# Moving the decay mask from a product to a sum, and PE work ahead of two waits, in a gated DeltaNet layer

## Chip, cores and metric

One Trainium2 chip, all eight cores of it, one launch. Core c computes the 64 tokens from 64c to 64c+63 of a sequence of 512, and for that the state of all tokens before them. The metric is the device time of the slowest core in microseconds (us), median of several runs. PE is the matrix engine (TensorE), DVE is VectorE, ACT is ScalarE, POOL is GpSimd, SP is the engine whose queue issues the DMAs.

## What is computed

One layer: a gated DeltaNet mixer, then a SwiGLU block, each behind an RMSNorm. The change touches the RMSNorm's sums, the gates and the decay matrix.

```python
def rmsnorm(x, w):
    y = x * lax.rsqrt(jnp.mean(x * x, axis=-1, keepdims=True) + EPS)
    return y * w
...
# gated_delta_rule_chunked, per head, chunks of tokens; gc is the running sum of the log decay g
decay = jnp.exp(jnp.where(incl, gc[..., :, None] - gc[..., None, :], -jnp.inf))
L = jnp.where(strict, jnp.einsum('bnhid,bnhjd->bnhij', k_beta, kc) * decay, 0.0)
...
sol = lax.linalg.triangular_solve(L + eye, rhs, left_side=True, lower=True, unit_diagonal=True)
```

The kernel uses chunks of 128 tokens (NT = 4 of them), so that the decay matrix of one head is four 128x128 tiles: exp(gc_i - gc_j) for j before i, zero elsewhere.

## The kernel before

**Weights.** Keys and values need a projection in split precision: POOL splits each weight unit (128x512) into a high part `whi` (a CAST, L659) and a low part `wlo` (a subtraction with two inputs from SBUF, L661), in a ring of four units. PE then makes three matmuls of 512 columns for each "K/V step" (L700): low x high, high x low, high x high. A K/V tile has eight steps, k = 0 to 7, two units. A "q step" (L712) is one plain fp32 matmul of 512 columns and shows as two records.

**The start.** PE's order is written out by hand: the first K/V tile (eight steps); the gates' projection (L778); `SOON` = 2 steps of the second K/V tile; the sum of squares of x over the features (L787 to L791), which waits until DVE has added the eight squared tiles (`xsq`, L1398 and L1400); steps up to `LATER` = 5; the turn of the gates into tokens by gates (L801), which waits for ACT's `rs_col`, made from the sum of squares; the last three steps; `Q_SUMS` = 1 q step; the running sums of the log decay (L812, L813), which wait for DVE's gate arithmetic (L1425 to L1444); q steps up to `Q_TURN` = 3; the transposition of the sums (L819); the rest of q; half a K/V tile; the keys' turn and products (L768, L762); the rest of that tile; a second q tile; then L911, which turns the matrix that DVE has built from keys and decay.

The transposed sums (`gc_rows`) go to DRAM and come back copied to every partition as `dcmat`, 128 x (2 heads x 4 chunks x 128), by two DMAs of SP's queue. For the first head pair DVE works on them, for the other seven POOL does.

**A head pair's decay matrix.** `exponents` (L504 to L512) waits for the rows, copies the own tokens' part into `qhat`, and makes min(gc_i - gc_j, 0) with eight TENSOR_SCALARs of 128x128, each with its per-partition gc_j. ACT's `decay` (L1203 to L1209) takes Exp, one instruction of 128x512 per head. `mask_decay` (L514 to L518) multiplies by the table `STRICT` of zeros and ones, one instruction of 128x512 per head, and signals `dc_done`; DVE's `times_decay` (L1488) waits for that.

**Head pairs 0 to 7.** For each pair g the triangular system is inverted by levels: 14 "halves" (7 levels x 2 heads, n = 0 to 13). Half n on PE: one K/V step of the next pair, a wait for `pmat` (DVE, L1605: PSUM times a table, one per half) and for `yr_copied` of the half two before, matmuls L934 and L941 (L941 alone in n = 12, 13), and for pairs 1 to 7 one hop of the previous pair's state chain. ACT copies the result back (L1275, two CASTs per half). Beside it DVE has the convolution taps: `va` (values, halves 2 to 9) and `kf` (next keys, halves 10 to 13), both L1466: a SCALAR_TENSOR_TENSOR of 128x512 with two inputs from SBUF. ACT's `decay` for the next pair stands in halves 7 and 8 (`DECAY_HALF` = 7), the table load for Silu behind half 9, the values' Silu behind halves 10 and 11.

POOL's queue in order, for pair g: units 0, 1, 2; then `exponents(g)`; unit 3; `mask_decay(g)`, which waits for ACT; units 4, 5; and `decayed_keys(g-1)` (L646, two instructions). It works one pair ahead of PE's halves.

Of the kernel before, what the change touches and what calls it, by code (L numbers as in the profile page):

```python
# [26 lines left out]
ALU = mybir.AluOpType  # L27
ACT = mybir.ActivationFunctionType
# [6 lines left out]
NT = T // P  # L35
# [20 lines left out]

IDENT, INCL, STRICT, PAIR = range(4)
LEVEL0 = 4
# [4 lines left out]

K_G, K_GC, K_NEG_EGC, K_DEC, K_EGL, K_BETA = range(6)


# [68 lines left out]
HOP_HALF = dict(zip(HOPS[:-1], list(range(10)) + [HALVES - 1]))  # L135
DECAY_HALF = 7
TAP_HALVES = (3, 4, 5, 6, 8, 9)
SILU_HALF = 9
SILU_HALF_LAST = 7

SOON, LATER = 2, 5
Y_CUT = COLS * 5 // 8
Q_SUMS, Q_TURN = 1, 3
X_TILES = (1, 1, 2, 2, 2)
# [6 lines left out]
def shape_constants():  # L151
    i = np.arange(P)
    row, col = i[:, None], i[None, :]
    eye = (row == col).astype(np.float32)
    tabs = [eye, (row <= col).astype(np.float32), (row < col).astype(np.float32),
            eye - ((col == row + 1) & (row % 2 == 0)).astype(np.float32)]
    for lv in LEVELS:
        b = 1 << (lv - 1)
        off = (row // (2 * b) == col // (2 * b)) & ((row // b) % 2 == 1) & ((col // b) % 2 == 0)
        tabs.append(eye - off.astype(np.float32))  # L160
    return np.ascontiguousarray(np.stack(tabs, 1).astype(np.float32).reshape(P, NCONST * P))


def build(nc, x_tiles, x_own, columns, ba_cols, kv_tiles, wide_tiles, out_tiles, ffn_tiles, down_tiles, fin_w, consts, out, decay_rows):
    with ExitStack() as ctx:
        def sem(name):
            return ctx.enter_context(nc.semaphore(name))
# [282 lines left out]
        kdec_done = sem("kdec_done")  # L450
        dc_done = sem("dc_done")
        dg_done = sem("dg_done")
# [49 lines left out]

        def exponents(engine, ops, g):

            engine.wait_ge(rows_in, 16 * (g + 1))
            ops.tensor_copy(qhat[g % 3][:, :, :], dcmat[:, :, NT - 1, last_own]).then_inc(qrow_copied, 1)  # L506
            engine.wait_ge(qrow_copied, g + 1)
            for a in range(2):
                for t in range(NT):
                    op = ops.tensor_scalar(dcmat[:, a, t, :], dcmat[:, a, t, :], gates[:, K_GC, 2 * g + a, t:t + 1], 0.0,  # L510
                                           ALU.subtract, ALU.min)
                op.then_inc(arg_done, 1)  # L512

        def mask_decay(engine, ops, g):  # L514

            for a in range(2):
                engine.wait_ge(dexp_done, g * 2 + a + 1)
                ops.tensor_tensor(dcmat[:, a, :, :], dcmat[:, a, :, :], over_tiles(STRICT), ALU.mult).then_inc(dc_done, 1)  # L518

# [114 lines left out]
        def _(pool):  # L634
# [17 lines left out]
            for m in range(1, GROUPS * UNITS_GROUP):  # L652
# [11 lines left out]
                if g > 0 and part == 2:  # L664
                    exponents(pool, nc.gpsimd, g)
                elif g > 0 and part == 3:
                    mask_decay(pool, nc.gpsimd, g)
                elif g > 0 and part == UNITS_GROUP - 1:
                    decayed_keys(g - 1)
# [456 lines left out]
        def _(act):  # L1126
# [75 lines left out]

            def decay(g, a):  # L1203

                if a == 0:
                    act.wait_ge(qrow_copied, g + 1)
                    nc.scalar.activation(qhat[g % 3][:, :, :], qhat[g % 3][:, :, :], ACT.Exp).then_inc(egrow_done, 1)
                act.wait_ge(arg_done, g * 2 + a + 1)
                nc.scalar.activation(dcmat[:, a, :, :], dcmat[:, a, :, :], ACT.Exp).then_inc(dexp_done, 1)  # L1209

# [9 lines left out]
            evac_q(0)  # L1220
            take_keys(0)
            for a in range(2):
                decay(0, a)
            key_length(0)
# [23 lines left out]
            def delta_rule(g):  # L1248
# [19 lines left out]
                for n in range(HALVES):  # L1268
# [8 lines left out]
                    for kind, t in HOP_HALF:  # L1277
                        if g > 0 and kind == "z" and HOP_HALF[kind, t] == n:
                            hop(g - 1, kind, t)
                    if DECAY_HALF <= n < DECAY_HALF + 2 and not is_last:  # L1280
                        decay(g + 1, n - DECAY_HALF)
                    since = n - (SILU_HALF_LAST if is_last else SILU_HALF)
# [96 lines left out]
        def _(dve):  # L1379
# [32 lines left out]
            def evac_kv(g, u):  # L1412
# [4 lines left out]
                else:  # L1417
# [33 lines left out]
            nc.vector.tensor_tensor(gl_gc[:, :], bank[5][:, HEADS * NT:2 * HEADS * NT], flat[K_GC],  # L1451
                                    ALU.subtract).then_inc(gate_dve, 1)
            evac_kv(0, 1)
            dve.wait_ge(gate_act, 7)
            dve.wait_ge(gate_dve, 9)

# [31 lines left out]
            def times_decay(g):  # L1488

                dve.wait_ge(kk_done, g + 1)  # L1490
                dve.wait_ge(c_chain, g * 3 + 2)
                for a in range(2):
                    dve.wait_ge(dc_done, g * 2 + a + 1)
                    for t in range(NT):
                        op = nc.vector.scalar_tensor_tensor(out=amat[:, a, t, :], in0=b4[4][:, t, :], scalar=cc[:, g, a, t:t + 1],
                                                            in1=dcmat[:, a, t, :], op0=ALU.mult, op1=ALU.mult)
                    op.then_inc(a_chain, 1)
# [8 lines left out]
            for j in range(CONV - 1, -1, -1):  # L1506
                convolve_k(0, j)
            exponents(dve, nc.vector, 0)
            column_factors(0)
            dve.wait_ge(const_in, 16)  # L1510
            mask_decay(dve, nc.vector, 0)
            times_decay(0)
# [247 lines left out]
```

## Time and profile before

| | |
|---|---|
| runs | 495.69 us median of 3 (495.66 to 497.88) |
| profiled execution | 497.66 us, its span 495.9 us on the slowest core, core 5 |
| spans of the eight cores | 480.4 to 495.9 us |
| PE busy | 467.8 us (94% of the span) |
| DVE, ACT, POOL busy | 305.0, 257.9, 190.7 us |
| granted PE clock, cores 5 and 2 | 0.977 and 0.981 of full; the others 0.995 to 1.000 |

PE is busy in nearly the whole span, so time is gained where PE waits or runs at the lower clock. "Granted clock" is 1.00 at 2.4 GHz and 0.50 at 1.2 GHz. In the rows, times are in us from the span's start unless marked ns.

### The profile page before, as it was taken

How to read it: one execution, taken by the hardware profiler on the slowest of the kernel's cores; microseconds unless marked ns; L12 is line 12 of the kernel's file. 1: busy time of each engine (PE TensorE's matmuls, PEld its weight loads, DVE VectorE, ACT ScalarE, POOL GpSimd, SP SyncE). 2: the span in 40 equal slices, each digit the busy share in tenths (PEclk: the TensorE clock that was granted, in tenths of full speed). 3: DMA queues.
4: the chain of work that ended last, by engine and by line, in shares of the span. 5: the costliest groups of instructions: out<-in, count | busy, mean ns of one | idle time of the engine just before them, and what ended most of it. 6: DMA issues, size and time to landing. Idle time of an engine off the chain costs nothing.

```text
span 495.9 us, 7830 instructions; the slowest of 8 cores (480.4 to 495.9 us)
## 1 busy us (share of the span) xinstructions
PE 467.8 (94%) x2887; PEld 353.4 (71%) x2887; DVE 305.0 (61%) x637; ACT 257.9 (52%) x615; POOL 190.7 (38%) x195
## 2 busy tenths in 40 slices
PE   1969999999999999999999999999999999899996
PEld 0655676688978997897889789789977776333432
DVE  1954569635896884988588698878968755100000
ACT  3613435972586577458646845865775572120111
POOL 1631103933784377178337817844740100000000
PEclk9977999999999998999899999999999999999999
DMA  7980795398031112012111101101044949999960
GB/s 185 355 297 5 237 389 222 126 367 329 29 107 44 42 44 73 26 30 86 44 44 44 57 34 43 40 1 44 0 170 164 362 176 301 325 330 342 370 282 21
DMA packets 10485, 76.71 MB, mean 155 GB/s; under 512 B 1168, under 2 KB 1616, under 8 KB 6992
## 3 DMA queue, kind: packets, MB, share of 16 engines
q1 hardware_dynamic: 10448, 76.22, 43.6%
q8 instruction: 23, 0.38, 0.3%
q14 instruction: 14, 0.11, 0.1%
HBM read 75.92 MB, written 0.29 MB: 154 GB/s over the span
## 4 chain that ended last, share of the span: by engine, by line
PE 82%; DVE 9%; issue 5%; DMA 2%; SPq 1%; ACT 1%; DVEq 0%; ACTq 0%
PE bank L700 23%; PE bank L941 9%; PE bank L1082 8%; PE bank L934 7%; PE bank L1103 4%; PE bank L750 3%; PE bank L735 3%; PE bank L712 3%; PE bank L968 3%; DVE kf L1466 2%; PE bank L859 2%; DMA xt<-in_x_tiles 2%; PE bank L866 2%; PE bank L838 2%; DVE pmat L1605 2%
## 5 line engine op out<-in xcount | busy, mean ns | idle before, releaser
L1275 ACT CAST yr<-bank 128x512 fp32r<-128x512 f32 (+1 forms) x224 | 106.7, 532 | 81.7 <-PE bank L941 81.6
L700 PE MATMUL bank<-h_hi,wlo 128*128 128x512 f32 x192 | 89.0, 464 | 11.1 <-DVE wlo L1388 10.3
L941 PE MATMUL bank<-yr,pmat 128*128 128x256 f32 (+1 forms) x448 | 75.3, 291 | 6.6 <-DVE pmat L1605 5.9
L1605 DVE TENSOR_TENSOR pmat<-bank,cst 128x512 fp32r<-128x512 f32 x112 | 76.2, 682 | 6.6 <-PE bank L941 5.3
L700 PE MATMUL bank<-h_hi,whi 128*128 128x512 f32 x192 | 78.5, 409 | 0.0
L700 PE MATMUL bank<-h_lo,whi 128*128 128x512 f32 x192 | 78.2, 407 | 0.0
L941 PEld LDWEIGHTS bank<-yr,pmat 128*128 128x128 f32 x448 | 60.0, 191 | 13.5 <-DVE pmat L1605 12.6
L934 PEld LDWEIGHTS bank<-pmat,yr 128*128 128x128 f32 x384 | 55.4, 189 | 15.8 <-DVE pmat L1605 5.0
L659 POOL CAST whi<-wraw 128x512 fp32r<-128x512 f32 x47 | 36.5, 777 | 77.1 <-PE bank L700 55.3
L661 POOL TENSOR_TENSOR wlo<-wraw,whi 128x512 fp32r<-128x512 f32 x47 | 63.5, 1352 | 3.8
L934 PE MATMUL bank<-pmat,yr 128*128 128x128 f32 x384 | 56.1, 268 | 0.0
L700 PEld LDWEIGHTS bank<-h_hi,wlo 128*128 128x128 f32 x192 | 38.1, 198 | 19.2 <-issue 12.3
L510 POOL TENSOR_SCALAR dcmat<-dcmat,gates 128x128 f32<-128x128 f32 x56 | 46.7, 849 | 0.7
L700 PEld LDWEIGHTS bank<-h_hi,whi 128*128 128x128 f32 x192 | 37.9, 197 | 8.8
L700 PEld LDWEIGHTS bank<-h_lo,whi 128*128 128x128 f32 x192 | 38.4, 200 | 4.2 <-issue 0.2
L1466 DVE SCALAR_TENSOR_TENSOR va<-raw,cols,va 128x512 f32<-128x512 f32 x48 | 37.0, 771 | 0.0
L1419 DVE TENSOR_TENSOR raw<-bank,rs_row 128x512 f32<-128x512 f32 x24 | 16.5, 688 | 31.3 <-PE bank L700 28.8
L1466 DVE SCALAR_TENSOR_TENSOR kf<-raw,cols,kf 128x512 f32<-128x512 f32 x24 | 33.9, 1412 | 0.1
L646 POOL TENSOR_TENSOR kdec<-ktok,cd 128x512 f32<-128x512 f32 x16 | 22.1, 1403 | 29.7 <-PE bank L866 29.7
L506 POOL COPY qhat<-dcmat 128x128 f32<-128x128 f32 x7 | 2.3, 322 | 76.4 <-DMA dcmat<-decay_rows 76.4
L1694 DVE TENSOR_TENSOR acts<-bank,sg 128x256 f32<-128x256 f32 (+1 forms) x6 | 2.4, 402 | 44.5 <-ACT sg L1359 44.5
L518 POOL TENSOR_TENSOR dcmat<-dcmat,cst 128x512 f32<-128x512 f32 x14 | 21.1, 1505 | 17.9 <-ACT dcmat L1209 17.9
(217 smaller groups left out, 746.2 us busy)
## 6 DMA issues: line engine op xcount, KB each, us to landing
big<-in_wide_tiles SPq DMA_DIRECT2D x6, 2048.0 KB, 17.5
wraw<-in_kv_tiles SPq DMA_DIRECT2D x23, 512.0 KB, 4.1
late<-in_ffn_tiles SPq DMA_DIRECT2D x5, 2048.0 KB, 13.8
big<-in_out_tiles SPq DMA_DIRECT2D x4, 2048.0 KB, 18.6
big<-in_ffn_tiles SPq DMA_DIRECT2D x4, 2048.0 KB, 14.9
late<-in_down_tiles SPq DMA_DIRECT2D x3, 2048.0 KB, 19.1
dcmat<-decay_rows SPq DMA_DIRECT2D x8, 512.0 KB, 3.9
last<-in_ffn_tiles SPq DMA_DIRECT2D x2, 2048.0 KB, 16.6
```

What stands on the lines that cost most here:

```text
L510: op = ops.tensor_scalar(dcmat[:, a, t, :], dcmat[:, a, t, :], gates[:, K_GC, 2 * g + a, t:t + 1], 0.0, ALU.subtract, ALU.min)
L518: ops.tensor_tensor(dcmat[:, a, :, :], dcmat[:, a, :, :], over_tiles(STRICT), ALU.mult).then_inc(dc_done, 1)
L646: nc.gpsimd.tensor_tensor(kdec[:, a, :, :], ktok[:, :, :], per_token(cd[:, g, a, :]), ALU.mult).then_inc(kdec_done, 1)
L659: nc.gpsimd.tensor_copy(whi[slot][:, :, :], src).then_inc(hi_ready, 1)
L661: nc.gpsimd.tensor_tensor(wlo[slot][:, :, :], src, whi[slot][:, :, :].bitcast(F32), ALU.subtract).then_inc(lo_ready, 1)
L700: mm = nc.tensor.matmul(bank[stream_bank(st)][:, :], w[m % RING][:, k % HALF, :], r[:, k, :], start=(k == 0 and j == 0), stop=(k == KD - 1 ...
L934: mm = nc.tensor.matmul(b4[a][:, t, :], yr[:, a, t, 1, :], pmat[:, a, t, :], start=True, stop=True)
L941: mm = nc.tensor.matmul(dst, pmat[:, a, t, :], src, start=True, stop=True)
L1082: mm = nc.tensor.matmul(bank[c % 3][j * OWN:(j + 1) * OWN, 0:width], h2[:, k % HALF, k // HALF, :], slot[:, k, cols], start=(n == 0), stop ...
L1275: op = nc.scalar.copy(yr[:, a, 2 * hf:2 * hf + 2, lo_half:hi_half, :], pair[:, :, lo_half:hi_half, :])
L1466: nc.vector.scalar_tensor_tensor(out=acc, in0=src, scalar=tap, in1=acc, op0=ALU.mult, op1=ALU.add).then_inc(done if j == 0 else step, 1)
L1605: nc.vector.tensor_tensor(pmat[:, a, :, :], b4[a][:, :, :], over_tiles(LEVEL0 + i), ALU.mult).then_inc(pm_done, 1)
```

## The change

The table `STRICT` (1 and 0) becomes `UNSEEN` (0 and -1e30), added ahead of Exp; the subtraction of gc_j moves into Exp as its per-partition bias, for which DVE makes -gc once (over `K_G`, no longer needed then). A bias belongs to one chunk, so that Exp is now eight instructions of 128x128 per pair, two behind each of the halves 6 to 9. `mask_decay` and its wait go. On PE `SOON`, `LATER`, `Q_SUMS`, `Q_TURN` become 5, 8, 3, 4: five steps instead of two ahead of the sum of squares, the other three ahead of the gates' turn, three q steps instead of one ahead of the running sums and one more (two before) ahead of their transposition.

```diff
-IDENT, INCL, STRICT, PAIR = range(4)
+IDENT, INCL, UNSEEN, PAIR = range(4)
+K_NEG_GC = K_G
+NEVER = -1e30
-DECAY_HALF = 7
+DECAY_HALF = 6
+DECAY_TILES = 2
-SOON, LATER = 2, 5
+SOON, LATER = 5, 8
-Q_SUMS, Q_TURN = 1, 3
+Q_SUMS, Q_TURN = 3, 4
-    tabs = [eye, (row <= col).astype(np.float32), (row < col).astype(np.float32),
+    tabs = [eye, (row <= col).astype(np.float32), np.where(row < col, 0, NEVER).astype(np.float32),
...
-        def exponents(engine, ops, g):
+        def mask_rows(engine, ops, g):
             engine.wait_ge(rows_in, 16 * (g + 1))
             ops.tensor_copy(qhat[g % 3][:, :, :], dcmat[:, :, NT - 1, last_own]).then_inc(qrow_copied, 1)
             engine.wait_ge(qrow_copied, g + 1)
             for a in range(2):
-                for t in range(NT):
-                    op = ops.tensor_scalar(dcmat[:, a, t, :], dcmat[:, a, t, :], gates[:, K_GC, 2 * g + a, t:t + 1], 0.0,
-                                           ALU.subtract, ALU.min)
-                op.then_inc(arg_done, 1)
-        def mask_decay(engine, ops, g):
-            for a in range(2):
-                engine.wait_ge(dexp_done, g * 2 + a + 1)
-                ops.tensor_tensor(dcmat[:, a, :, :], dcmat[:, a, :, :], over_tiles(STRICT), ALU.mult).then_inc(dc_done, 1)
+                ops.tensor_tensor(dcmat[:, a, :, :], dcmat[:, a, :, :], over_tiles(UNSEEN), ALU.add).then_inc(arg_done, 1)
...
                 if g > 0 and part == 2:
-                    exponents(pool, nc.gpsimd, g)
-                elif g > 0 and part == 3:
-                    mask_decay(pool, nc.gpsimd, g)
+                    mask_rows(pool, nc.gpsimd, g)
...
-            def decay(g, a):
-                if a == 0:
+            def decay(g, a, first):
+                if a == 0 and first == 0:
...
-                nc.scalar.activation(dcmat[:, a, :, :], dcmat[:, a, :, :], ACT.Exp).then_inc(dexp_done, 1)
+                for t in range(first, first + DECAY_TILES):
+                    op = nc.scalar.activation(dcmat[:, a, t, :], dcmat[:, a, t, :], ACT.Exp, bias=gates[:, K_NEG_GC, 2 * g + a, t:t + 1])
+                if first + DECAY_TILES == NT:
+                    op.then_inc(dexp_done, 1)
...
-                    if DECAY_HALF <= n < DECAY_HALF + 2 and not is_last:
-                        decay(g + 1, n - DECAY_HALF)
+                    part = n - DECAY_HALF
+                    if 0 <= part < 2 * NT // DECAY_TILES and not is_last:
+                        decay(g + 1, part * DECAY_TILES // NT, part * DECAY_TILES % NT)
...
+            nc.vector.tensor_scalar(flat[K_NEG_GC], flat[K_GC], -1.0, None, ALU.mult).then_inc(gate_dve, 1)
...
-                    dve.wait_ge(dc_done, g * 2 + a + 1)
+                    dve.wait_ge(dexp_done, g * 2 + a + 1)
...
-            exponents(dve, nc.vector, 0)
+            dve.wait_ge(const_in, 16)
+            mask_rows(dve, nc.vector, 0)
             column_factors(0)
-            dve.wait_ge(const_in, 16)
-            mask_decay(dve, nc.vector, 0)
```

## Rows read from the trace of the kernel before

**Rows 1.** The cores' spans and mean granted clock.

```profile
core 0: 480.4 us, clock 1.000
...
core 2: 493.3 us, clock 0.981
...
core 5: 495.9 us, clock 0.977
```

**Rows 2.** Waits of PE on core 5, the whole span: total, times, longest.

```profile
PE bank L941 <- DVE pmat L1605: 5.9, 6, 1.0
...
PE bank L787 <- DVE xsq L1400: 4.0, 1, 4.0
```

**Rows 3.** Waits of PE on core 2, the same view.

```profile
PE bank L787 <- DVE xsq L1400: 2.8, 1, 2.8
```

**Rows 4.** PE's timeline on core 5 (start, us, instruction, idle before it).

```profile
23.14 0.40 PE L700 MATMUL bank<-h_hi,wlo 128*128 128x512 f32 x1
...
24.30 0.39 PE L700 MATMUL bank<-h_hi,whi 128*128 128x512 f32 x1
28.69 1.13 PE L787 MATMUL bank<-xsq,ones 128*128 128x512 f32 x2 [4.01 <-DVE xsq L1400]
...
41.42 1.91 PE L712 MATMUL bank<-big,h_own 128*128 128x512 f32 x2
```

**Rows 5.** PE's timeline on core 0, the same work.

```profile
23.86 1.02 PE L787 MATMUL bank<-xsq,ones 128*128 128x512 f32 x2
...
31.27 1.02 PE L712 MATMUL bank<-big,h_own 128*128 128x512 f32 x2
```

**Rows 6.** Busy time by stretch on core 5; the clock is the third number from the end.

```profile
30.00:33.00 3.00, 3.00 (x14) 2.68 (x15) 0.60 (x6) 1.39 (x5) 0.00 (x0) 0.50 0.93 325
43.60:47.00 3.40, 3.40 (x12) 1.65 (x11) 2.67 (x7) 1.81 (x5) 0.04 (x1) 1.00 0.03 2
190.30:193.60 3.30, 3.30 (x14) 2.50 (x14) 0.15 (x1) 2.45 (x4) 2.88 (x3) 0.50 0.27 102
256.00:271.50 15.50, 15.50 (x111) 14.40 (x110) 12.97 (x28) 9.84 (x21) 11.36 (x13) 1.00 0.10 38
```

**Rows 7.** DVE's timeline on core 5: the gates, and behind the first decay rows' landing.

```profile
37.52 0.29 DVE L1425 TENSOR_TENSOR gate_in<-bank,rs_col 128x128 f32<-128x128 f32 x1 [3.75 <-PE bank L801]
...
39.45 0.27 DVE L1444 SCALAR_TENSOR_TENSOR gates<-sp__133,ealog 128x64 f32<-128x64 f32 x1
...
55.91 1.66 DVE L510 TENSOR_SCALAR dcmat<-dcmat,gates 128x128 f32<-128x128 f32 x8
...
58.18 1.29 DVE L518 TENSOR_TENSOR dcmat<-dcmat,cst 128x512 f32<-128x512 f32 x2
...
64.23 0.69 DVE L1605 TENSOR_TENSOR pmat<-bank,cst 128x512 fp32r<-128x512 f32 x1 [0.90 <-PE bank L911]
```

**Rows 8.** Line 1466 on core 5: duration in ns, least, median, most.

```profile
L1466 DVE SCALAR_TENSOR_TENSOR va<-raw,cols,va x48: 734/744/1197, 74.4 to 397.9; 128x512 f32<-128x512 f32 x48
L1466 DVE SCALAR_TENSOR_TENSOR kf<-raw,cols,kf x24: 751/1658/1867, 45.8 to 362.9; 128x512 f32<-128x512 f32 x24
```

**Rows 9.** POOL's timeline on core 5, halves 2 to 11 of one pair.

```profile
257.44 6.75 POOL L510 TENSOR_SCALAR dcmat<-dcmat,gates 128x128 f32<-128x128 f32 x8
...
268.56 1.29 POOL L518 TENSOR_TENSOR dcmat<-dcmat,cst 128x512 f32<-128x512 f32 x1 [2.33 <-ACT dcmat L1209]
...
272.98 1.29 POOL L661 TENSOR_TENSOR wlo<-wraw,whi 128x512 fp32r<-128x512 f32 x1
```

**Rows 10.** PE's timeline on core 5, half 13 of the same pair.

```profile
277.85 0.66 PE L941 MATMUL bank<-yr,pmat 128*128 128x128 f32 x4 [0.97 <-DVE pmat L1605]
```

**Rows 11.** ACT's timeline on core 5, same pair and the one before.

```profile
244.04 2.18 ACT L1317 ACTIVATE vn<-bank,nk 128x128 f32<-128x128 f32 x8 [1.37 <-PE bank L977]
...
269.69 0.65 ACT L1209 ACTIVATE dcmat<-dcmat 128x512 f32<-128x512 f32 x1
...
272.37 1.28 ACT L1284 ACT_TABLE_LOAD   x1
```

More of the change, by code:

```diff
@@ L450, in build @@
         kdec_done = sem("kdec_done")
-        dc_done = sem("dc_done")
         dg_done = sem("dg_done")
@@ L1221, in _ @@
             take_keys(0)
+            act.wait_ge(gate_dve, 10)
             for a in range(2):
-                decay(0, a)
+                for first in range(0, NT, DECAY_TILES):
+                    decay(0, a, first)
             key_length(0)
@@ L1452, in _ @@
                                     ALU.subtract).then_inc(gate_dve, 1)
+            nc.vector.tensor_scalar(flat[K_NEG_GC], flat[K_GC], -1.0, None, ALU.mult).then_inc(gate_dve, 1)
             evac_kv(0, 1)
             dve.wait_ge(gate_act, 7)
-            dve.wait_ge(gate_dve, 9)
+            dve.wait_ge(gate_dve, 10)
             def convolve(g, j, tile, acc, first_st, step, done, per_round, at):
```

## The prediction

> **What bounds the kernel now.** I read the cores first, because the metric is the slowest one. Core 5 sets it; it and core 2 are some 13 us behind core 0, and they alone have a clock near 0.98 [rows 1]. Then I read PE's waits. PE is busy nearly always, and core 5 has two waits that this change can reach: 4.0 us once, ahead of the sum of squares, for DVE's last addition, and six times about 1.0 us for a late `pmat` [rows 2]. Core 2 has the first one too, at 2.8 us [rows 3]; core 0's sum of squares starts with no wait before it [rows 5].
>
> Then the clock. Behind its 4.0 us wait core 5 runs at 0.50, that is 1.2 GHz, and is back at 2.4 GHz at 43.6 us at the latest [rows 6]. So the wait costs twice: its own length, and a stretch at half speed. Core 0 needs 7.4 us from the start of the sum of squares to its first q step (23.86 to 31.27) [rows 5]; core 5 needs 12.7 us (28.69 to 41.42) for the same instructions [rows 4]. A fall of the clock is not confined to this place: core 5 is at 0.50 from 190.3 to 193.6 us too [rows 6], in a pair where nothing but the 1.0 us wait of half 13 comes before it.
>
> **Part 1, the order on PE.** At 2.4 GHz six K/V matmuls start within 1.16 us, 0.23 us apart [rows 4], so a step of three is 0.70 us and the three steps that move ahead of the sum of squares are 2.1 us. They need a unit that POOL has split by then (its second pair of units is for steps 4 to 7 of this tile), and I find PE waiting for no unit near it in core 5 [rows 2]. They fill 2.1 us of the 4.0 us, which leaves 1.9 us of wait: the sum of squares itself starts at 28.69 as before, since DVE's and ACT's work ahead of it isn't touched. Core 2's wait falls to 0.7 us, and on core 0, which has none, the steps only change places: 0 there.
>
> What follows depends on the clock, and I weigh two outcomes. If the 1.9 us wait (with the narrow matmuls of the sums behind it) lets the clock fall as the 2.8 and 4.0 us waits did, the slow stretch stays about as long in us and only the filled 2.1 us are gained. If the clock holds, the path from the sum of squares to the first q step is core 0's 7.4 us less the 2.1 us already done, 5.3 us, where core 5 takes 12.7: 7.4 us gained; and the first q step's two records span 1.02 us, not 1.91 [rows 4, 5], another 0.9 us: 8.3 us in all. The evidence leans to the fall: the only sums of squares with a wait before them were followed by it, both times, and a single 1.0 us wait was enough at 190 us. I take 2.1 us.
>
> The gates: `LATER` = 8 puts three steps between sum of squares and L801 as before, so L801 waits no more than now. Between L801 and the running sums stand three q steps in place of three K/V steps and one q step. At full clock a q step is two records, about 0.86 us by core 0's 1.02 us for both less the overlap of the last [rows 5], so 2.6 us; from L801's end to the gates' log decay DVE and ACT take 2.2 us (37.52 to 39.72) [rows 7]. That covers it with 0.4 us to spare; at the low clock there is more cover. If the cover failed it would cost a few tenths once. The transposition follows one q step later, not two: it gives back 0.9 us of the 1.7 us by which core 0's sums move. The decay rows come at worst 0.9 us later there, and the DMAs in SP's queue behind them (z weights) with them; at core 5 all of this comes earlier, with PE.
>
> **Part 2, the first pair on DVE.** Eight TENSOR_SCALARs (1.66 us) and two masks (1.29 us) become two additions, 1.29 us by the masks' row [rows 7]; -1.66 us. Exp's eight small instructions end later than the two large ones: ACT's 128x128 instruction costs 0.27 us (eight in 2.18), the 128x512 one 0.55 to 0.65 [rows 11], so four are 1.1 us; the second head's end 1.1 us later, partly beside DVE's column factors. Net between -1.6 and -0.5 us, all off the path: PE's L911 comes after DVE has finished, and DVE then waits 0.90 us for PE [rows 7]. I count 0. The new -gc instruction is one of 128x64, at most 0.2 us once, on DVE ahead of the second tile's evacuation: 0.
>
> **Part 3, POOL in pairs 1 to 7.** Per pair POOL loses eight TENSOR_SCALARs (6.75 us) and its wait for ACT (2.33 us), and has two additions of 1.29 us ahead of Exp in place of the masks behind it [rows 9]. POOL is no bound, so this by itself is 0. What it does is move POOL's later work. `pmat` is late in half 13 because the `kf` taps before it take 1.66 us in the median and up to 1.87 us, where `va` taps, the same form, take 0.74 us [rows 8]; beside the slow ones POOL runs its two-input subtraction (272.98 us) [rows 9], beside most `va` taps its TENSOR_SCALARs. So it is POOL's two-input instructions that stretch DVE's. After the change the additions end near 260 us (257.44 and two of 1.29), units 3 and 4 follow at once, about 2 us each, unit 5 as soon as half 7's step has freed its place, by my count of halves of some 2.06 us about 266, and the decayed keys to about 270.5. Nothing waits in POOL when the `kf` taps begin at 271.5 until half 11 frees the next unit at 273.6. At most one tap is then caught, and `pmat` for half 13 is ready about when PE wants it. That takes off the 0.97 us wait [rows 10], six times: 5.9 us [rows 2].
>
> The price is in halves 3 to 9. There DVE is busy 12.97 of 15.5 us [rows 6], 2.5 us of slack, and five `va` taps now meet additions, two subtractions and decayed keys. A tap that starts first keeps its 0.74 us and POOL waits; one that starts inside POOL's 1.29 us waits for its end. Walking the queues through the pair I get delays of 0, 0.6, 0, 0, 0.2 to 0.9 and 0.4 us for the six taps, together 1.2 to 1.9 us, under the slack. The bounds per tap are 0 and 1.3 us.
>
> The Trainium skill, "SBUF — State Buffer", section "SBUF: two separate sides", says that VectorE and GpSimd share one pair of ports as an exclusive lock for the whole instruction, taken by whichever starts first, when VectorE's has two SBUF inputs. The medians agree [rows 8]; by that rule every tap could be caught once, which is the bad rival below, and by the walk's order most aren't.
>
> **Part 4, ACT.** Eight instructions of 0.27 us per pair for two of 0.55 to 0.65: +0.9 to +1.1 us, 0.5 us more behind each of halves 6 and 9, none more behind 7 and 8. Halves 6 to 8 have idle ACT time beside them (it is busy 9.84 of 15.5 us [rows 6]). Behind half 9 stand the table load (1.28 us, 272.37) [rows 11] and the copy for half 10, which half 12 needs; it would be done near 275.2 us where PE wants it at about the same time. So ACT is late next: 0 to 0.3 us per pair, I take 0.1, 0.6 us in six.
>
> `times_decay` now waits for Exp and no longer for the mask; Exp ends behind half 9, and the product stands behind half 13: 0.
>
> **Sum.** The profiled execution, 497.66 us with 1.8 us around its span, is 2.0 us over the median 495.7; the differences are taken off the median. 495.7 - 2.1 (order on PE) - 5.9 (half 13) + 0.6 (ACT) = 488.3 us. Fewer late `pmat`s may also spare falls like the one at 190 us, up to 1.7 us each (3.3 us at half speed) [rows 6]; not counted, kept for the range.
>
> **Rivals.**
> A, the likeliest, chance 0.43: as summed, 488.3 us; its own range 485 to 491.
> B, the clock holds on the late cores, 0.22: 495.7 - 8.3 - 5.9 + 0.6 = 482.1 us. For it: the wait is half as long. Against: the fall at 190 us [rows 6].
> C, the clock falls and half 13's wait only moves, into halves 4 to 10 or to ACT in half 12, 0.18: 495.7 - 2.1 = 493.6 us. For it: the slack is thin in both places.
> E, the clock holds and the waits move, 0.09: 487.4 us.
> D, slower, 0.08: POOL's two-input instructions now stand beside the `va` taps and DVE becomes the bound of halves 3 to 9. If each of five taps is caught for 1.3 us, 6.5 us less 2.5 of slack less the 0.97 recouped is 3.0 us per pair, 18.2 in six; 495.7 - 2.1 + 18.2 = 511.8 us. It decides from 3.8 us of delay per pair (2.5 + 0.97 + 2.1/6), 0.76 us per tap. Against it: the walk's 1.2 to 1.9 us.
>
> **How the numbers follow.** The prediction is A's. 480.5 us takes in B with one spared fall, 494.0 takes in C; D beyond it and a few tails are left out. A measurement of this kernel tells 0.5%, 2.5 us, from no change, so faster means under 493.2. A, B, E and a third of C are faster: 0.80. The rest of C and a mild D are the same: 0.13. Slower: 0.07.
>
> **What would show it.** Right: on the core with the late sum of squares, fifteen K/V records of the second tile ahead of it and a wait about 2.1 us shorter; `kf` taps mostly near 0.75 us, some `va` taps near 1.3; no wait of 1.0 us for `pmat` in half 13; POOL's unit 3 starting near 260 and not 264 in that pair. The clock of that core right behind the sum of squares decides between A and B. Wrong: PE waits for `pmat` in halves 4 to 10 or for `yr` in half 12 of about 1 us per pair; a unit of POOL late for step 4; or spans of cores 0, 1 and 4 that don't shrink by some 5 us, which would say that part 3 gives nothing.

## The result and the profile after

The changed kernel takes 488.68 us (median of 4 runs, 488.00 to 489.03) against 495.68 us for the kernel before beside it: ratio 0.985, 95% interval 0.981 to 0.989. The forecast was 488.3 us. Left out here and below are runs in which a whole die ran at a lower clock, and runs over 1.5% above the fastest of the same kernel, which also takes out executions of the kernel before that had late cores.

The number came out of terms that were partly wrong, and two of the errors cancel. The profiled execution took 488.35 us. These are its cores, to be set against [rows 1].

```profile
core 0: 482.4 us, clock 0.995
core 1: 482.6 us, clock 0.994
core 2: 479.9 us, clock 1.000
core 3: 480.7 us, clock 1.000
core 4: 485.0 us, clock 0.995
core 5: 481.1 us, clock 0.998
core 6: 486.6 us, clock 0.994
core 7: 482.3 us, clock 0.997
```

The slowest core is 9.3 us faster (495.9 to 486.6), but it is another core, and the undisturbed ones gained less: the changed kernel's cores 2, 3 and 5 take 479.9 to 481.1 us, where core 0 took 480.4 before. Cores 0, 1 and 4 did not gain at all in this pair of executions (480.4, 482.6 and 482.2 us before; 482.4, 482.6 and 485.0 now). The waits of PE on core 6 (total, times, longest) answer to [rows 2].

```profile
PE bank L925 <- ACT yr L1271: 1.5, 3, 0.7
PE bank L778 <- DVE xsq L1397: 1.3, 1, 1.3
...
PE bank L803 <- DVE gates L1441: 0.7, 1, 0.7
...
PE bank L925 <- DVE pmat L1602: 0.4, 2, 0.2
```

The six waits of 1.0 us for `pmat` are gone. The sum of squares (now L778) still waits on this core, 1.35 us. What comes behind it stands in PE's timeline (start, us) and in the busy time by stretch, whose third number from the end is the clock; both answer to [rows 4] and [rows 6].

```profile
26.43 0.39 PE L691 MATMUL bank<-h_hi,whi 128*128 128x512 f32 x1
28.16 1.13 PE L778 MATMUL bank<-xsq,ones 128*128 128x512 f32 x2 [1.35 <-DVE xsq L1397]
...
35.06 2.84 PE L703 MATMUL bank<-big,h_own 128*128 128x512 f32 x6
38.60 0.41 PE L803 MATMUL bank<-gates,cst 128*128 128x64 f32 x2 [0.69 <-DVE gates L1441]
```

```profile
30.40:33.80 3.40, 3.40 (x9) 2.51 (x8) 0.69 (x1) 1.55 (x5) 0.00 (x0) 0.50 0.95 313
33.80:36.00 2.20, 2.20 (x12) 1.45 (x11) 0.61 (x3) 0.26 (x1) 0.18 (x1) 1.00 0.59 233
205.00:220.50 15.50, 15.25 (x103) 13.41 (x102) 14.86 (x26) 9.49 (x22) 12.19 (x11) 1.00 0.23 79
```

The clock did fall, as case A had it, but for 3.4 us and not for the 13.7 us of core 5 before. So this core goes from the sum of squares to its first q step in 6.9 us (28.16 to 35.06), where core 5 needed 12.7 us, 5.8 us less; 2.1 us of that is the work already done.

The third row above is 15.5 us of a steady pair (one of pairs 1 to 6), about halves 3 to 9: DVE is busy for 14.86 us where it was busy for 12.97 [rows 6]. Over the 48 steady pairs of the eight cores the mean went from 13.06 to 14.44 us. Line 1464 (duration in ns, least, median, most) says why, against [rows 8]:

```profile
L1464 DVE SCALAR_TENSOR_TENSOR va<-raw,cols,va x48: 734/1174/1751, 68.4 to 388.6; 128x512 f32<-128x512 f32 x48
L1464 DVE SCALAR_TENSOR_TENSOR kf<-raw,cols,kf x24: 729/893/1837, 41.2 to 352.1; 128x512 f32<-128x512 f32 x24
```

The `kf` taps fell from 1.66 to 0.89 us in the median, the `va` taps rose from 0.74 to 1.17. POOL's timeline against [rows 9], and the taps that meet it on DVE:

```profile
206.76 0.29 POOL L508 COPY qhat<-dcmat 128x128 f32<-128x128 f32 x1 [7.80 <-DMA dcmat<-decay_rows]
207.13 2.98 POOL L511 TENSOR_TENSOR dcmat<-dcmat,cst 128x512 f32<-128x512 f32 x2
210.06 1.07 POOL L652 CAST whi<-wraw 128x512 fp32r<-128x512 f32 x1
211.21 1.29 POOL L654 TENSOR_TENSOR wlo<-wraw,whi 128x512 fp32r<-128x512 f32 x1
...
218.06 2.50 POOL L639 TENSOR_TENSOR kdec<-ktok,cd 128x512 f32<-128x512 f32 x2
```

```profile
207.22 1.75 DVE L1464 SCALAR_TENSOR_TENSOR va<-raw,cols,va 128x512 f32<-128x512 f32 x1
...
209.49 1.17 DVE L1464 SCALAR_TENSOR_TENSOR va<-raw,cols,va 128x512 f32<-128x512 f32 x1
```

How long the taps take turns on a few tenths of a us. POOL starts when the decay rows land. In this pair that is 7.5 us behind the pair's turn (199.22), the additions are 0.09 us ahead of the first `va` tap, and the tap takes 1.75 us. On core 1, in the same pair, they come 0.24 us behind the first tap, which keeps its 0.74 us (POOL, then DVE):

```profile
204.77 3.35 POOL L511 TENSOR_TENSOR dcmat<-dcmat,cst 128x512 f32<-128x512 f32 x2
```

```profile
204.53 0.74 DVE L1464 SCALAR_TENSOR_TENSOR va<-raw,cols,va 128x512 f32<-128x512 f32 x1
```

The 48 steady pairs fall into two groups by this. In 27 the first tap took over 1.3 us; POOL had started at most 7.6 us behind the turn, the six taps took 7.5 us together, and the pair took 42.3 us. In the other 21 POOL started later than that, the taps took 5.9 us, and the pair took 41.7 us. Before the change the taps took 4.7 us, and a pair without a fall of the clock 42.6 us in most cases.

The loss that no case had is in the first head pair. There PE waits for ACT, and ACT stands in its queue behind half 6 for POOL's decay rows (core 6, ACT's timeline, then PE's):

```profile
80.37 0.31 ACT L1198 ACTIVATE qhat<-qhat 128x128 f32<-128x128 f32 x1 [0.67 <-POOL qhat L508]
82.30 0.69 ACT L1201 ACTIVATE dcmat<-dcmat,gates 128x128 f32<-128x128 f32 x2 [1.61 <-POOL dcmat L511]
```

```profile
84.09 0.63 PE L925 MATMUL bank<-pmat,yr 128*128 128x128 f32 x4 [0.43 <-ACT yr L1271]
...
87.43 0.63 PE L925 MATMUL bank<-pmat,yr 128*128 128x128 f32 x4 [0.74 <-ACT yr L1271]
```

On core 0 it is DVE that is late instead, with a tap and the convolution of q (3.03 us; 0.98 before) stretched beside POOL, and one wait of PE of 2.4 us, behind which the clock fell for 3.4 us (DVE's timeline, then PE's):

```profile
78.49 1.85 DVE L1464 SCALAR_TENSOR_TENSOR va<-raw,cols,va 128x512 f32<-128x512 f32 x1
80.26 3.03 DVE L1523 SCALAR_TENSOR_TENSOR qacc<-qraw,cols,qacc 128x64 f32<-128x64 f32 x4
```

```profile
83.95 0.66 PE L925 MATMUL bank<-pmat,yr 128*128 128x128 f32 x4 [2.37 <-DVE pmat L1602]
```

That makes this core's first pair the longest of the eight, 59.0 us. From the start of one turn of the decay matrix to the next, mean of the eight cores, the first pair went from 55.5 to 57.1 us, the six after it from 42.7 to 42.0 us; from the last turn to the end it is 118.8 us in both kernels.

### The profile page after: what moved, and what is told of

Same layout as the page of the kernel before. It is cut to its first block, busy times and chain, and to the rows that moved or that the text cites. A ratio compares the mean times of both kernels' runs of the same rounds, so it can differ in the third digit from the quotient of the medians.

```text
span 486.6 us, 7816 instructions; the slowest of 8 cores (479.9 to 486.6 us)
## 1 busy us (share of the span) xinstructions
PE 463.2 (95%) x2887; PEld 346.5 (71%) x2887; DVE 308.5 (63%) x630; ACT 267.2 (55%) x663; POOL 144.5 (30%) x139
## 4 chain that ended last, share of the span: by engine, by line
PE 78%; DVE 8%; DMA 6%; ACT 3%; issue 3%; SPq 1%; POOL 0%; DVEq 0%; ACTq 0%
PE bank L691 23%; PE bank L932 9%; PE bank L1073 8%; PE bank L925 7%; PE bank L1094 4%; DMA dcmat<-decay_rows 4%; PE bank L741 3%; PE bank L959 3%; DMA xt<-in_x_tiles 2%; PE bank L850 2%; PE bank L703 2%; PE bank L857 2%; DVE va L1464 2%; DVE pmat L1602 2%; PE bank L829 2%
## 5 line engine op out<-in xcount | busy, mean ns | idle before, releaser
L691 PE MATMUL bank<-h_hi,wlo 128*128 128x512 f32 x192 | 87.1, 453 | 10.8 <-DVE wlo L1385 8.7
L691 PE MATMUL bank<-h_hi,whi 128*128 128x512 f32 x192 | 77.1, 402 | 0.0
L691 PE MATMUL bank<-h_lo,whi 128*128 128x512 f32 x192 | 76.8, 400 | 0.0
L932 PE MATMUL bank<-yr,pmat 128*128 128x256 f32 (+1 forms) x448 | 74.8, 289 | 2.0 <-ACT yr L1271 0.7
L925 PEld LDWEIGHTS bank<-pmat,yr 128*128 128x128 f32 x384 | 54.0, 190 | 22.3 <-DVE pmat L1602 10.4
L654 POOL TENSOR_TENSOR wlo<-wraw,whi 128x512 fp32r<-128x512 f32 x47 | 65.1, 1385 | 3.8
L932 PEld LDWEIGHTS bank<-yr,pmat 128*128 128x128 f32 x448 | 59.9, 191 | 8.3 <-issue 7.0
L925 PE MATMUL bank<-pmat,yr 128*128 128x128 f32 x384 | 57.2, 271 | 2.2 <-ACT yr L1271 1.5
L1464 DVE SCALAR_TENSOR_TENSOR va<-raw,cols,va 128x512 f32<-128x512 f32 x48 | 52.6, 1095 | 0.0
L639 POOL TENSOR_TENSOR kdec<-ktok,cd 128x512 f32<-128x512 f32 x16 | 19.9, 1269 | 38.4 <-PE bank L857 38.4
L1619 DVE SCALAR_TENSOR_TENSOR fmat<-bank,cst 128x512 fp32r<-128x512 f32 x16 | 11.0, 690 | 25.6 <-PE bank L959 25.6
L1314 ACT ACTIVATE vn<-bank,nk 128x128 f32<-128x128 f32 x60 | 16.4, 382 | 12.8 <-PE bank L968 12.8
L1201 ACT ACTIVATE dcmat<-dcmat,gates 128x128 f32<-128x128 f32 x64 | 22.2, 406 | 2.0 <-POOL dcmat L511 1.6
```

What stands on the lines that cost most here:

```text
L639: nc.gpsimd.tensor_tensor(kdec[:, a, :, :], ktok[:, :, :], per_token(cd[:, g, a, :]), ALU.mult).then_inc(kdec_done, 1)
L654: nc.gpsimd.tensor_tensor(wlo[slot][:, :, :], src, whi[slot][:, :, :].bitcast(F32), ALU.subtract).then_inc(lo_ready, 1)
L691: mm = nc.tensor.matmul(bank[stream_bank(st)][:, :], w[m % RING][:, k % HALF, :], r[:, k, :], start=(k == 0 and j == 0), stop=(k == KD - 1 ...
L925: mm = nc.tensor.matmul(b4[a][:, t, :], yr[:, a, t, 1, :], pmat[:, a, t, :], start=True, stop=True)
L932: mm = nc.tensor.matmul(dst, pmat[:, a, t, :], src, start=True, stop=True)
L1201: op = nc.scalar.activation(dcmat[:, a, t, :], dcmat[:, a, t, :], ACT.Exp, bias=gates[:, K_NEG_GC, 2 * g + a, t:t + 1])
```

## The experiments

Theory: POOL's two-input instructions set how long DVE's taps take, in the steady pairs and in the first pair, and the new order on PE acts only on cores whose squares come late. Rivals: the order alone or the clock made the gain; the first pair's loss is ACT's new queue order alone; the wait ahead of the squares must go altogether.

In the table, "slowest" and "middle" are the mean over the runs of the slowest core and of the median of the eight; they pool the runs of all comparisons (before 26, changed 11, which takes in e11's 7, e1 11, the others 2 to 6). "First" and "steady" are the pair lengths in the profiled execution, means over the cores; those of e2 and e11 took 492.3 and 491.2 us, with one core 11 us behind the fastest. Times are in us, intervals are those of the ratio to the kernel before in the same comparison.

| kernel | time | ratio (95%) | slowest | middle | first | steady |
|---|---|---|---|---|---|---|
| before | 492.2 | | 490.4 | 484.3 | 55.5 | 42.7 |
| changed | 488.4 | | 485.8 | 480.9 | 57.1 | 42.0 |
| e1_order_only | 490.4 | 0.994 (0.990–0.998) | 488.5 | 484.6 | 56.1 | 42.6 |
| e2_decay_only | 489.4 | 0.988 (0.982–0.994) | 486.6 | 481.4 | 57.3 | 42.1 |
| e3_first_pair_late | 484.0 | 0.979 (0.973–0.985) | 482.1 | 479.4 | 56.7 | 41.7 |
| e4_eight_ahead | 488.5 | 0.988 (0.984–0.993) | 486.7 | 483.2 | 57.5 | 42.0 |
| e5_select | 482.7 | 0.982 (0.976–0.988) | 481.4 | 478.9 | 56.5 | 41.7 |
| e6_eight_and_late | 486.9 | 0.988 (0.982–0.994) | 485.1 | 481.9 | 57.4 | 41.9 |
| e7_select_and_late | 485.9 | 0.987 (0.979–0.995) | 483.8 | 478.8 | 56.6 | 41.6 |
| e8_all_late | 485.7 | 0.987 (0.981–0.994) | 484.4 | 478.7 | 57.1 | 41.5 |
| e9_select_again | 483.4 | 0.982 (0.975–0.988) | 481.8 | 478.6 | 56.0 | 41.8 |
| e10_select_all_late | 480.7 | 0.978 (0.970–0.985) | 479.3 | 476.7 | 56.5 | 41.4 |
| e11_change_again | 487.7 | 0.994 (0.987–1.001) | 485.2 | 480.6 | 57.0 | 41.9 |

**The order alone** (kernel before, with the change's order on PE).

```diff
-SOON, LATER = 2, 5
-Q_SUMS, Q_TURN = 1, 3
+SOON, LATER = 5, 8
+Q_SUMS, Q_TURN = 3, 4
```

> The kernel before with the new order on PE alone (5, 8, 3, 4). Theory: the order removes about 2 us of wait and most of the slow stretch of the late cores, and has nothing to do with the head pairs; their intervals stay at 42.6 us with half 13's wait in them and the first at 55.2. The late cores' start of pair 0 moves from 63.6 to about 57.5 us: 489.5 us, faster than before by about 6. Rival (the prediction's case A): only 2.1 us come from the order, 493.6 us, and the rest of the gain is the decay's.

The kernel takes 490.4 us, 3.0 us less than the kernel before in this comparison (493.4): half of the 6 us expected, and more than the rival's 2.1. The middle core stays (484.3 to 484.6). The slowest gains 1.9 us against the table's first row and 2.7 us against the kernel before in the same comparison (491.2). Cores more than 8 us behind the fastest one of their run were 1.5 of eight before and are 0.5. On core 3 half 13's waits are all there and the gates' sums have begun to wait:

```profile
PE bank L941 <- DVE pmat L1605: 5.9, 6, 1.0
...
PE bank L812 <- DVE gates L1444: 1.2, 1, 1.2
```

**The decay table alone** (changed kernel, old order).

```diff
-SOON, LATER = 5, 8
-Q_SUMS, Q_TURN = 3, 4
+SOON, LATER = 2, 5
+Q_SUMS, Q_TURN = 1, 3
```

> The changed kernel with the old order on PE (2, 5, 1, 3). Theory: pairs 1 to 6 take 41.6 to 42.4 us (0.5 us less each, and no fall of the clock in half 13), the first pair up to 2 us more; the late cores keep their 2.8 to 4.0 us wait and the long slow stretch. 491 to 494 us. Rival: the decay table is worth its predicted 5.3 us in full: 490.4 us or less.

489.4 us is below the 491 to 494 expected and on the rival's side, but the steady pairs are as expected, 42.1 us, and give 3.8 us in six, not 5.3. The middle core gains 2.9 us and the late cores are 1.5 of eight again: the two parts act on different cores. So the order alone did not make the gain. Put on top of the decay table, the order takes another 0.8 us off the slowest core (486.6 to 485.8), less than the 1.9 to 2.7 us that it gives alone. On core 3 the wait of 1.9 us is followed by 6.8 us at half clock (waits, then stretches):

```profile
PE bank L778 <- DVE xsq L1397: 1.9, 1, 1.9
```

```profile
26.80:33.60 6.80, 6.80 (x25) 5.34 (x24) 3.07 (x11) 1.56 (x5) 0.93 (x1) 0.50 0.95 320
```

**The first pair's Exp one half later** (changed kernel, first pair only).

```diff
+parts = {7: (0, 1), 8: (2, 3)}.get(n, ()) if g == 0 else (part,) ...
```

> The changed kernel, with pair 1's Exp behind halves 7 and 8 of pair 0 (four small ones each, as before the change), all later pairs as changed. Theory: ACT stood in half 6 for rows that had not landed; half a level later they have, so pair 0 loses ACT's part of its 2.3 us on cores like core 6 of the profile (57.5 to about 56 us), and nothing on cores where DVE is late instead: 487.0 to 488 us. Rival: pair 0's loss is all DVE's, from POOL's two-input instructions: 488.7 us as the changed kernel.

484.0 us is faster than both the theory (487 to 488) and the rival (488.7). The first pair took 56.7 us, 0.4 less than in the changed kernel. The rest of the gain is in the steady pairs, where nothing was edited: they were shorter too (41.7), with no wait of PE over 0.15 us in any of them, and the middle core is at 479.4. The additions meet the first `va` tap in only 3 of its 48 steady pairs, against 27 in the changed kernel; those 3 took 42.2 us, the other 45 took 41.7. So where POOL's queue stands beside DVE's matters as much as its length. Why this edit moves it so far was not isolated.

**All eight K/V steps ahead of the squares**, with three q steps between squares and gates' turn; and the same with the first pair's Exp later.

```diff
-SOON, LATER = 5, 8
-Q_SUMS, Q_TURN = 3, 4
+SOON, LATER = 8, 8
+Q_EARLY, Q_SUMS, Q_TURN = 3, 6, 7
...
+            for k in range(Q_EARLY):
+                project_q(0, k)
```

> The changed kernel with all eight K/V steps of the second tile ahead of the sum of squares and three q steps (into a bank of their own) between it and the gates' turn, three more ahead of the running sums. Theory: the late cores' remaining wait of 0.9 to 1.4 us goes and with it the fall of the clock (1.7 us), and q steps hide the gate arithmetic for which two cores waited 0.7 and 1.5 us: 3 us off the late cores, 485.7 us. Rival: the clock falls for the narrow matmuls of the sums, not for the wait, and the decay rows come later and delay pair 0: no faster than 488.7 us.

> Eight K/V steps ahead of the sum of squares with q steps behind it, and pair 1's Exp behind halves 7 and 8. Theory: eight steps ahead took the fall of the clock away, and its gain was lost in pair 0, where ACT waited for rows that come later still; with Exp half a level later most of that comes back: 484 to 486 us. Rival: three steps fewer behind the sum of squares cost PE time by themselves, for the gates' arithmetic: 488 us.

e4 takes 488.5 us, as the rival had it. No core waits for the squares any more and none has the clock fall right behind them, but the middle core is 2.3 us slower than with the change, and the slowest is not faster. The squares start at 27.1 to 29.8 us where they started at 25.6 to 28.2, and the gates and the decay rows follow them. e6 takes 486.9 us, between theory and rival; its middle core is at 481.9, 1.0 us over that of the changed kernel. Filling the wait further loses more than it gives.

**Selection in place of the addition** (changed kernel, pairs 1 to 7): POOL's `affine_select` keeps the places with j before i and writes -1e30 elsewhere. It reads one input.

```diff
-ops.tensor_tensor(dcmat[:, a, :, :], dcmat[:, a, :, :], over_tiles(UNSEEN), ALU.add)
+ops.affine_select(dcmat[:, a, :, :], dcmat[:, a, :, :], [[0, NT], [1, P]], ALU.is_gt, NEVER, base=0, channel_multiplier=-1)
```

> The changed kernel, with POOL masking pairs 1 to 7 by a selection on position (one input from SBUF, fills -1e30) in place of adding the table (two inputs). Theory: only POOL's two-input instructions stretch DVE's va taps; the first two taps of a pair, at 1.75 and 1.17 us beside the additions, go back to 0.74 us, PE's small waits in halves 4 to 6 go, and pairs 1 to 6 take 41.6 us or less where they now take 42.3: about 2.5 us less than the changed kernel, 486 us. Rival: any POOL instruction stretches them, or the wait in half 4 is ACT's: no change, 488.7 us. Should POOL's selection itself be slow (over 3 us), Exp starts late and the pairs get longer.

> The kernel with the selection on POOL (e5) once more, beside the changed kernel and beside a third version in one comparison. Theory (POOL's two-input additions cost DVE's taps about 0.3 us per pair and the first pair 0.5 us): mean span of the cores about 479 us against 482 for the changed kernel, steady pairs 41.7 us against 42.0, time 482 to 485 us. Rival (e5's 482.7 us was a lucky set of cores without a wait ahead of the sum of squares): time 486 to 488 us, mean span not under 481 us.

Both measurements agree: 482.7 and 483.4 us, steady pairs 41.7 and 41.8, middle core 478.9 and 478.6. It is no luck of one set of cores. No first `va` tap took over 1.17 us in either, where 27 of 48 took over 1.3 in the changed kernel. So the additions are what stretches it. What these runs do not separate is the number of inputs from the length: the selection is also half as long (0.63 us against 1.27 at the least), and a tap that begins inside it is held up too, for 0.99 us in the median. Nor is the steady pairs' gain proof by itself, as e3 has 41.7 us with the additions in place.

**Selection or later Exp, combined.** e7 is e5 with e3's edit. e8 is the changed kernel with all four Exp tiles of a head in one half, behind halves 7 and 8, in every pair. e10 is e8 with the selection.

```diff
-DECAY_HALF = 6
-DECAY_TILES = 2
+DECAY_HALF = 7
+DECAY_TILES = 4
```

> The selection of e5 and pair 1's Exp behind halves 7 and 8. Theory: both gains add: 481.5 to 483 us, the fastest. Rival: the late Exp alone already brings the pairs to 41.6 us, as its profile shows, and the selection adds nothing: 484 us.

> The changed kernel with Exp for every pair behind halves 7 and 8, four small ones each. Theory: in pair 0 as with pair 1's Exp alone late (about 1 us less at least); in pairs 1 to 6 ACT now has 1.2 us of Exp behind each of two halves, beside copies that PE needs two halves later, and no Exp ahead of the table load behind half 9, which takes 0.1 us of wait in half 12 away: 484 to 486 us, as with pair 0 alone. Rival: ACT becomes late in halves 9 and 10 by some tenths in each pair: 487 us or more.

> Selection on POOL as in e5, and all four Exp tiles of a head in one half, behind halves 7 and 8, in every pair as in e8. Theory (the two remedies act on different waits, the selection on DVE's taps, the later Exp on ACT's copy for half 7): steady pairs 41.3 us, first pair 56.3 us, mean span 477.5 us, time 481 to 484 us unless several cores wait ahead of the sum of squares. Rival (both give back the same wait): steady pairs 41.6 us and a mean span of 479 us, as e5.

e7 rests on two runs, 485.9 us where 481.5 to 483 was expected, and adds nothing to e5: middle core 478.8. e8 has the same middle core, 478.7, with steady pairs of 41.5 us but the first pair as in the changed kernel (57.1, where 1 us less was expected); three of its profiled cores waited for the squares.

e8 keeps POOL's additions, and they meet the first tap as often (25 of 48 pairs). Both groups of pairs are shorter than in the changed kernel: 41.8 against 42.3 us, and 41.2 against 41.7. Two pairs in which every tap took the same time show where: core 1 of the changed kernel (turn at 196.54) and core 5 of e8 (turn at 236.09) are within 0.02 us of each other up to half 12's last K/V matmul. From there to L932 it is 0.52 us in the one and 0.24 in the other (PE's timeline, changed, then e8):

```profile
222.12 0.40 PE L691 MATMUL bank<-h_hi,whi 128*128 128x512 f32 x1
222.64 0.64 PE L932 MATMUL bank<-yr,pmat 128*128 128x128 f32 x4
```

```profile
261.68 0.40 PE L691 MATMUL bank<-h_hi,whi 128*128 128x512 f32 x1
261.92 0.56 PE L932 MATMUL bank<-yr,pmat 128*128 128x128 f32 x4
```

ACT's copy for half 10 begins 24.9 us behind the turn in the changed kernel and 24.4 in e8, because two of the Exp instructions and behind them the table load stand ahead of it. Half 13 adds the rest, 0.45 us in all.

e10 is the best kernel of the study, 480.7 us: steady pairs 41.4 (41.3 expected), first pair 56.5 us, and POOL's selection and the tap that met it take this long (core 7):

```profile
201.97 1.67 POOL L514 TENSOR_SCALAR_AFFINE_SELECT dcmat<-dcmat 128x512 f32<-128x512 f32 x2
```

```profile
202.19 0.96 DVE L1468 SCALAR_TENSOR_TENSOR va<-raw,cols,va 128x512 f32<-128x512 f32 x1
```

**The change once more**, beside e9 and e10.

> The changed kernel itself, beside the two above. Every theory: 487 to 489 us, steady pairs 42.0 us, first pair 57 us, mean span 482 us; the slowest cores are those whose squares come late, and where PE waits over 1.1 us for them the clock falls right behind.

487.7 us, as expected. The ratio's interval reaches 1.001 because the kernel before counts at 488.8 us in this comparison, from seven executions of which four had no late core, where it was at 493.4 and 492.2 in the two others; the median of all its seventeen executions here is 493.9 us. So the change gains less over an execution of the kernel before that happens to have no late core, and the ratio of 0.994 is no measure of its usual gain. How much a late core costs varies too. In e9, with the same order on PE, core 3 waited 1.7 us for the squares and then had 10.2 us at half clock (waits, then stretches):

```profile
PE bank L782 <- DVE xsq L1401: 1.7, 1, 1.7
```

```profile
29.50:39.70 10.20, 10.20 (x28) 6.72 (x28) 3.62 (x11) 2.42 (x8) 3.69 (x4) 0.50 0.55 191
```

With the new order the slow stretch was 3.4 us behind waits of 0.9 to 1.5 us, 10.2 behind 1.6 and 1.7, but 13.7 behind 2.0 and 6.8 behind 2.4 (both in e11's profiled execution); with the old order it was 6.8 us behind 1.9 and 2.1 (e2) and 13.7 behind 2.8 and 4.0. So the order's gain on a late core ranges from about the work it moves, 2 us, to the 6 us of the first result. What sets the length of the slow stretch stays open.

## Why the prediction came out as it did

**The order on PE: -2.1 predicted.** Mis-sized for the pair of executions it was made for: there core 6 reaches the first pair 6.0 us earlier than core 5 did (57.6 against 63.6), because the clock was back after 3.4 us. Case A had the slow stretch stay as long, case B had none, and the truth lay between. Over many runs the slowest core gains 1.9 to 2.7 us by the order alone, which is about the predicted size, and 0.8 us on top of the decay table. The fifteen K/V records and the shorter wait came as described.

**Half 13: -5.9 predicted.** The mechanism was right and the size too large. PE's idle time over 0.15 us in the steady pairs fell from 5.7 to 0.3 us per core, but the pairs shrank by 0.7 us each, 4.2 us in six, and about 1.1 of that is clock falls that no longer happened (six on the eight cores before, 1.3 to 1.5 us each). Halves 12 and 13 gave what was forecast: from the start of the last K/V matmul to that of L941, now L932, half 13 fell from 1.38 to 0.51 us in the median and half 12 stayed at 0.51. The step that failed is "under the slack". The walk gave the six taps 1.2 to 1.9 us more and the first one none; they took 2.8 us more in the 27 pairs in which the additions met the first one (0.9 us of it there) and 1.2 us more in the other 21, 2.1 us in the mean. And a slack summed over halves 3 to 9 does not serve each single half. The 21 pairs are 0.9 us shorter than before, as predicted, and the 27 only 0.3. The `pmat`s are late by tenths there, which shows less as idle PE than in the waits of the weight loads of L934, now L925 (core 6, before and after):

```profile
PEld bank L934 <- DVE pmat L1605: 5.0, 10, 0.8
```

```profile
PEld bank L925 <- DVE pmat L1602: 10.4, 23, 0.8
```

So case C's move of the wait happened in part. e5, with the selection, got 1.0 us per pair, and so did e3, whose additions seldom meet the first tap.

**ACT: +0.6 predicted, 0.1 per pair.** Against the kernel before it is no more than that: half 12 takes as long as it did (0.51 us), though now ACT's copy is what is late there, and `pmat` was before. But the term hides what it cost. With `pmat` in time, PE could have gained in half 12 too. e8, where no Exp stands behind half 9, takes 0.23 us there and 0.1 us less in half 13, and its pairs are 0.5 us shorter, 3 us in six.

**The first pair: 0 predicted.** This is the step that was missed. I weighed the first pair's DVE work and not that POOL's and ACT's work for the second pair stands beside it, where the convolution of q and the `z` copies also are. PE's idle time from 50 to 100 us rose from 0.2 to 1.7 us per core, the pair by 1.6 us. Undoing the early Exp gives back 0.4 us for the first pair alone (e3) and nothing in e8; the selection (e5, e9) gives back 0.6 to 1.1, and the two together (e7, e10) 0.5 to 0.6. So 0.5 to 1.2 us over the old 55.5 remains in each of these but e8. e1 shows 0.6 us that comes with the order. How the rest divides between ACT's order and POOL's additions is not shown.

**The gates' cover: 0.4 us to spare.** It failed on two of eight cores, by 1.5 and 0.7 us, more than the few tenths I allowed. The gates' chain takes 2.2 us on five cores as read in [rows 7], but 4.1 and 3.3 us on cores 4 and 6, where POOL split units beside it.

**The sum.** Between core 5 before and core 6 after: -6.0 us up to the first pair, +2.3 in it, -5.5 in the six steady pairs (3.0 of it two clock falls that core 5 had), together, but for rounding, the 9.3 us of the spans; the prediction had -7.4. Between the medians it is 7.0 us. That the forecast is 0.4 us from the median is partly these errors cancelling, partly which cores were late: over all runs the slowest core gained 4.6 us and the middle one 3.4. One sign of being wrong that the prediction named did come: the spans of cores 0, 1 and 4 did not shrink by some 5 us. In that pair of executions they stayed or grew by up to 2.8. But the middle core's 3.4 us over all runs and e2 show that parts 3 and 4 give something, only less than the 5.3 us they were given.

**The bad rival.** D needed 3.8 us of delay per pair; the taps took 2.8 us more where it was worst and 2.1 in the mean.

## What to carry to other kernels

When work of one engine is moved off a busy place, add its price to each single step that it now stands beside, and look at the first turn of the loop apart: there other work sits in the same queues. A late core's wait can be filled by a few steps of other work, but filling it wholly made the middle core 2.3 us later. Before POOL's work is placed beside DVE's two-input instructions, time what each form does to them, and ask whether a shorter one does the same: here the selection took the middle core from 480.9 to 478.9 us. The choice of place was worth as much: putting ACT's Exp behind two halves in place of four (e8) gave 478.7, and both together 476.7.

## What the runs showed of the hardware

- A tap of DVE (two inputs, 128x512) takes 0.74 us alone. Over the eight cores of the changed kernel it took 1.23 us in the median when it began while POOL was in a two-input instruction (about 280 of them) and 1.05 us inside a CAST of 128x512 (about 50). Inside the selection of e5 it took 0.99 us (39), and inside POOL's TENSOR_SCALARs of 128x128, before, 0.74 us (153).
- The Trainium skill, "SBUF — State Buffer", section "SBUF: two separate sides", says that the shared ports are locked for whole instructions by whichever engine starts first, when VectorE has two SBUF inputs and GpSimd reads SBUF. The taps inside two-input instructions, a CAST and the selection agree; the 153 taps beside TENSOR_SCALARs that waited for nothing do not.
- Nor did beginning first always protect: in the kernel before, a `kf` tap that began at 272.95 us took 1.86 us beside POOL's subtraction that began at 272.98 [rows 9]. Where POOL's two-input instruction began 24 to 32 ns behind the tap, the tap took 1.85 to 1.87 us in 94 of 95 cases on the eight cores of the kernel before. Where it began 38 ns or more behind, none of the 73 taps took over 1.13 us there, nor any of 66 in the changed kernel. So "a tap that starts first keeps its 0.74 us" fails for starts this close, and these near ties, twelve or so per core, are what made `pmat` late in half 13.
- The selection of 128x512 takes 0.63 us on POOL in the fastest case, the addition with a table 1.27 us.
- The clock fell 0.2 to 0.4 us behind the last narrow matmul of the sums on each of the three cores of the changed kernel that had waited 1.1 us or more for the squares, and on none of the others there; it was back after 3.4 us on all three. The other traces with this order on PE show that 1.1 us is no sharp limit: a core of e1 waited 1.11 us without a fall, and a core of e11 waited 0.94 us and had one.
